# Moving one head's chunk-state products up by one projection unit in a two-layer hybrid decoder kernel

## What was changed

In each turn of the loop over the heads the step `hg_state(h)` moves up: it now stands directly behind `hg_attn(h,1)`, ahead of `f_1(n)`, `u hq(n)` (in the last turn `u cq(1)`) and `hg_norm(h-1)`. This holds for PE, ACT (which has no part in `hg_state`) and DVE alike. No instruction is added or taken away. The banks that `take` hands out shift accordingly.

```diff
-        p += [("hg_attn", h, 0)] + ([("f_0", n)] if more else []) + [u("gate_c", 2 * h + 1), ("hg_attn", h, 1)]
-        p += ([("f_1", n)] if more else []) + [nxt[1]] + ([("hg_norm", h - 1)] if h else []) + [("hg_state", h)] + ([("f_2", n)] if more else [])
+        p += [("hg_attn", h, 0)] + ([("f_0", n)] if more else []) + [u("gate_c", 2 * h + 1), ("hg_attn", h, 1), ("hg_state", h)]
+        p += ([("f_1", n)] if more else []) + [nxt[1]] + ([("hg_norm", h - 1)] if h else []) + ([("f_2", n)] if more else [])
```

## The program it belongs to

```python
def step(state, xs):                       # one chunk of tokens, all heads
    qc, kc, vc, lfc = xs
    b = jnp.cumsum(lfc, axis=2)
    o_inter = jnp.einsum('bhck,bhkv->bhcv', qc * jnp.exp(b), state)
    ...
    attn = jnp.einsum('bhtk,bhtsk,bhsk->bhts', qc, decay, kc)
    o = o_inter + jnp.einsum('bhts,bhsv->bhtv', attn, vc)
    new_state = jnp.exp(b_last[:, :, 0, :])[..., None] * state + \
        jnp.einsum('bhsk,bhsv->bhkv', kc * jnp.exp(b_last - b), vc)
    return new_state, o
```

## The kernel as it stood

| | |
|---|---|
| median of 3 runs | 2075.39 us (2075.37 to 2075.83) |
| the profiled execution, its own time | 2075.72 us |
| its span from first to last instruction | 2073.8 us |
| busy in the span: PE, DVE, ACT | 2061.0, 1200.1, 892.5 us |
| mean granted TensorE clock | 0.999 of full speed |

### Its profile

The page is one execution under the profiler, slowest core; times in us unless marked ns, Lnnn a source line. Parts: engine busy times, 40 slices in busy tenths (PEclk is TensorE's granted clock), DMA queues, the critical chain, the costliest instruction groups (busy, mean ns, idle before and its releaser), DMA issues.

```text
span 2073.8 us, 34657 instructions
## 1 busy us (share of the span) xinstructions
PE 2061.0 (99%) x12535; PEld 1697.9 (82%) x12535; DVE 1200.1 (58%) x1855; ACT 892.5 (43%) x1404; POOL 0.4 (0%) x5
## 2 busy tenths in 40 slices
PE   9999999999999999999999999999999999999998
PEld 8888887788888888888878888777888888888887
DVE  6768876665655544443276787766656555444332
ACT  7656534453444332322275665434544433323223
POOL 0000000000000000000000000000000000000000
PEclk9999999999999999999999999999999999999999
DMA  6323232244343333333243323222334323333331
GB/s 185 82 74 96 68 82 72 57 121 112 98 119 92 92 102 97 97 94 95 77 129 88 83 74 84 64 77 76 108 106 127 100 85 95 99 102 92 95 97 64
DMA packets 360839, 194.66 MB, mean 94 GB/s; under 512 B 29676, under 2 KB 350808, under 8 KB 360664
## 3 DMA queue, kind: packets, MB, share of 16 engines
q1 hardware_dynamic: 356280, 186.99, 32.7%
q10 hardware_dynamic: 4384, 5.38, 0.8%
HBM read 190.24 MB, written 2.10 MB: 93 GB/s over the span
## 4 chain that ended last, share of the span: by engine, by line
PE 97%; DVE 1%; issue 1%; ACT 0%; DMA 0%; DVEq 0%; SPq 0%; ACTq 0%
PE PS L644 27%; PE PS L646 27%; PE PS L645 27%; PE PS L678 4%; PE PS L942 1%; PE PS L892 1%; PE PS L820 1%; PE PS L730 1%; PE PS L732 1%; PE PS L731 1%; PE PS L897 1%; PE PS L832 0%; DMA xin<-in_x 0%; PE PS L698 0%; PE PS L700 0%
## 5 line engine op out<-in xcount | busy, mean ns | idle before, releaser
L1074 ACT ACTIVATE wH<-raw 128x1024 fp32r<-128x1024 f32 (+3 forms) x382 | 376.8, 987 | 849.4 <-PE PS L646 782.3
L644 PE MATMUL PS<-hH,wH 128*128 128x512 f32 x1568 | 617.4, 394 | 0.1
L645 PE MATMUL PS<-hL,wH 128*128 128x512 f32 x1568 | 610.5, 389 | 0.0
L646 PE MATMUL PS<-hH,wL 128*128 128x512 f32 x1568 | 610.5, 389 | 0.0
L1476 DVE TENSOR_TENSOR wL<-raw,wH 128x1024 fp32r<-128x1024 f32 (+3 forms) x382 | 431.7, 1131 | 193.9 <-ACT wH L1074 193.3
L644 PEld LDWEIGHTS PS<-hH,wH 128*128 128x128 f32 x1568 | 294.4, 188 | 63.5 <-issue 2.8
L645 PEld LDWEIGHTS PS<-hL,wH 128*128 128x128 f32 x1568 | 294.5, 188 | 61.6 <-issue 1.9
L646 PEld LDWEIGHTS PS<-hH,wL 128*128 128x128 f32 x1568 | 294.4, 188 | 61.7
L1440 DVE TENSOR_TENSOR gate<-PS,rh 128x512 f32<-128x512 f32 x92 | 63.6, 691 | 173.5 <-PE PS L646 173.2
L644 PE MATMUL PS<-fH,wH 128*128 128x512 f32 x352 | 136.9, 389 | 0.0
L646 PE MATMUL PS<-fH,wL 128*128 128x512 f32 x352 | 136.9, 389 | 0.0
(11 more groups left out here) (352 smaller groups left out, 2955.0 us busy)
## 6 DMA issues: line engine op xcount, KB each, us to landing
raw<-in_w_in SPq DMA_DIRECT2D x106, 512.0 KB, 3.9
raw<-in_ffn_w_in SPq DMA_DIRECT2D x88, 512.0 KB, 3.8
raw<-in_xa_w_kv SPq DMA_DIRECT2D x32, 512.0 KB, 3.9
raw<-in_ffn_w_out SPq DMA_DIRECT2D x32, 512.0 KB, 3.9
raw<-in_w_mix_out SPq DMA_DIRECT2D x16, 512.0 KB, 4.1
raw<-in_xa_w_q SPq DMA_DIRECT2D x16, 512.0 KB, 3.9
raw<-in_xa_w_o SPq DMA_DIRECT2D x16, 512.0 KB, 3.9
raw<-in_ffn_w_out SPq DMA_DIRECT2D x16, 384.0 KB, 3.4
```

The costliest lines, as they stand in the source:

```text
L644: nc.tensor.matmul(o, w0, xh(k0 + k), start=(first and k == 0), stop=False)
L645: nc.tensor.matmul(o, w0, xl(k0 + k), start=False, stop=False)
L646: ins = nc.tensor.matmul(o, w1, xh(k0 + k), start=False, stop=(last and k == kts - 1))
L1074: nc.scalar.activation(weights_of(n, wH, NS), weights_of(n, raw, NR), ACT.Copy).then_inc(*did("scalar", "hi", n))
```

## Measured

New time over old: 1.0121, so slower.

The changed kernel takes 2100.99 us (median of 4 runs, 2100.15 to 2101.60), the kernel before in the same session 2075.48. The ratio is 1.0121, with a 95% interval of 1.0109 to 1.0133: slower by 25.5 us. The profiled execution took 2100.15 us, with a span of 2098.1, 24.3 more than before.

The account below looks back on a forecast made before the run. PE, busy 2061.0 of 2073.8 us, was taken as the bound, so new waits are paid in full. A layer costs 4 x 2.2 + 0.7 + 0.8 = 10.3 us, two 20.6, on 2075.39: 2096.0, range 2092 to 2105.

Parts of the forecast that it names:

- The first step: PE reaches the products early and waits for ACT's copy into suft, 2.20 us plus hand-over in each head.
- the boundaries: On PE, products next to levels save one change between small and large matmuls: 0.05 us gained a head.
- the sum: Over both layers: 4 x 2.2 + 0.7 + 0.8 = 10.3 us a layer, 20.6 in all.
- The hand-over: From the end of ACT's copy to PE's next piece: 0.05 us, added to the 2.20 us wait.
- The carry: DVE's adds ahead of f_1 delay the next head's copy: 0.7 us more in second head, 0.8 in third.
- The likeliest case: Whole kernel: waits on PE plus carried lag, clock staying at full speed, 2096.0 us; chance 0.50.
- the clock falls: Rival: PE's clock drops behind four to eight waits, 4 to 18 us on top, likeliest 2102; chance 0.20.
- work resumes within about 3 us: Reason given against the clock rival: PE's pauses behind the levels are short, and a full unit follows the products.
- Late levels: Rival: lag reaches the next hg_attn on PE, 0.5 us in three heads of both layers, 2099; chance 0.06.
- Not slower: Rival: ACT copies ahead of gate_c's split, table load and Tanh, so no wait; 2074 to 2075.4; chance 0.04.
- No carry: Rival: PE waits for the copy but the lag is lost on the way, 8 x 2.2 = 17.6, 2093.0; chance 0.20.

Follow-up runs that it names:

- wait_filled: Kernel before, with PE waiting for ACT's copy behind the levels and nine overwritten large matmuls run in that wait: 2094.16 us.
- fill: Changed kernel, with nine overwritten large matmuls on PE between the levels and the products: 2095.36 us, ratio 1.0094.
- wait_only: Kernel before, its order kept on every engine, with PE merely waiting for ACT's copy behind the second half's levels: 2101.79 us, ratio 1.0128.
- copy_mid: Changed kernel, with ACT's copy placed between gate_c's split and its table load: 2084.19 us, ratio 1.0044.
- copy_first: Changed kernel, with ACT making the copy ahead of everything gate_c gives it: 2085.42 us, ratio 1.0045.

## Looking back

### Why the prediction was right, and where it was not

**The first step held.** The copy that `hq` covered is waited for. The prediction has 2.25 us for the wait with the hand-over, and six of the eight waits measure 2.26 to 2.31. Eight of 2.26 are 18.1 us, less 0.5 for the boundaries 17.6, which is the sum's figure. (The 18.3 of wait_filled is near it, but is no price of its own, as its nine matmuls last as long by themselves.) The hand-over is 0.13 rather than the 0.05 of the earlier trace rows.

**The boundaries** are worth 0.06 us a head on the mean, from nothing to 0.12; 0.05 was taken.

**The carry was right in its mechanism and too large for the kernel as it ran.** In the second layer's second head, where no clock fell, the scan came 10.84 us behind the start of `y_c` (1223.47 here against 1212.63 in the rows above), which is a lag of 1.13 over the 9.71 of the earlier trace rows; 1.1 was forecast. In the third head ACT then has no idle time left ahead of its split, and the wait is 2.99, where 2.2 + 0.8 was the sum:

```profile
1223.47 1.22 DVE L1634 TENSOR_TENSOR_SCAN gsums<-restart,t 128x512 f32<-128x512 f32 x1
```

```profile
1244.03 0.64 ACT L1223 ACTIVATE t<-t 128x512 f32<-128x512 f32 x1
1244.57 1.04 ACT L1074 ACTIVATE wH<-raw 128x1024 fp32r<-128x1024 f32 x1
...
1247.46 0.36 ACT L1258 ACTIVATE suft<-PS 128x256 f32<-128x256 f32 x1
```

The other three places where a carry was expected show 0.03 to 0.14 instead of 0.7 and 0.8, and each of them comes after a head in which the clock fell. The 1.54 us by which PE was slower there are about the lag of 1.1 to 1.7, so ACT and DVE could come up again. In fill, where nothing falls, the carry is 2.3 us in four places, against 3.0 forecast.

**The clock was put with the rivals and decided the size.** The likeliest case was 2096.0, with the clock at 1.00; the measured 2101.0 is the case called "the clock falls", likeliest 2102, to which 0.20 was given. The range of 2092 to 2105 was drawn to reach into it. The step that failed is the weighing: "work resumes within about 3 us" was taken as a reason against, while the earlier trace rows had shown a fall about that long after PE's last work. A fall costs 1.54 us, inside the 1 to 2.2 worked out from the end of the trace; four of eight waits brought one in the profiled execution, and the long wait had no privilege: three of the four were 2.26 to 2.31. That the time stayed in the range is in part luck: wait_only, with eight waits of 2.35 to 2.36, had three falls in its profiled execution, and a fall behind all eight would by this account have brought over 2105, out of the range (an estimate: four falls of 1.54 on the 2100.15 of this execution, with or without the 1.0 of carry). The Trainium skill, in "TensorE: Matmul & The Clock Gate", section "HAM oscillation — how this bites in real kernels", has this effect for pauses in which data are waited for; the low clock behind the waits of this trace agrees. The example on that page is of waits of some 3 to 5 us, which the prediction does not say; here a fall followed 2.26, and in copy_mid 1.91. The runs wait_filled and fill show that matmuls of no use in the pause keep the clock up.

**The other rivals.** "Late levels" was priced at 2099 and did not occur in the changed kernel; it appeared in copy_first, where the wait for the copy is mostly gone (3.9 us in six places). That the wait gives DVE the time is the likely reason, and was not tested by itself. "Not slower" needed the copy ahead of `gate_c`; copy_first does just that and is still 9.5 us slower, since that rival forgot the adds. "No carry" is what is nearly left when the clock falls in the preceding head.

**What was not seen beforehand**: with the wait removed, DVE's adds set a second limit beneath the first, worth 9.5 us. The prediction charged them only what they add to the wait.

### What to carry to other kernels

Before a producer and its consumer are put next to each other, look at where the consumer's operand stands in the queue of the engine that makes it: here a copy of 0.36 us stood behind 3 us of another step's work, and the unit between was its cover. On an engine that is busy for 99% of the span, a wait of 2 us costs more than its length when the clock falls behind it, so price a new pause on the tensor engine as the pause plus that loss. And when a wait is taken away and only part of the time comes back, read the waits again: the next limit may have been running just beneath it.

### What the runs showed of the hardware

The granted clock fell to half after pauses of PE of 2.26 to 2.99 us, in four of eight like places in one execution and not in the other four; in copy_mid it fell once after 1.91, and not after another of 1.91 and one of 1.99, and in copy_first not after four of 1.41 to 1.44. A low stretch lasted 3.4 us (170.3 to 173.7) and cost 1.54. Nine matmuls into a bank that is overwritten, run in the same pause, kept it at 1.00, and were worth 5.6 us in the changed kernel and 7.6 in wait_only. A table load on ACT took 1.28 us each time, and in the changed kernel it stood in the path of PE eight times.
